# A hybrid SSD and gated-DeltaNet step: eight operand subtractions moved from VectorE to GpSimd, and the order of the convolution's taps turned round

## What was changed

The eight differences (four kinds, two column blocks) go from VectorE to GpSimd, where they stand between `sums_of(0)` and `last_sum(0)`; both of a kind are now counted one after the other in `T_made`, which changes the counts that the readers wait for. VectorE splits the first weights ahead of the scaling and takes the forms 1 and 6 in turn with nothing between. ScalarE splits the first weights before it takes form 0. In the steady part, the taps of tile 0 go before those of tile 1, from `j` of 1 (before, those of tile 1 went first, from `j` of 0), the first tap of both tiles follows in the next pair, the SiLU at the end of the convolution comes at `j` of 4 and 6 in place of 3 and 6, and the stores of the convolved tiles follow that order.

```diff
--- before.py
+++ after.py
@@ -269,7 +269,7 @@
             if f in (0, 1, 6):
                 eng.wait_ge(scaled.sem, scaled.at(2 * b + (f == 6), 1 if f == 0 else 2))
             else:
-                eng.wait_ge(T_made.sem, T_made.at({3: (0, 3), 4: (1, 4), 2: (2, 5), 5: (6, 7)}[f][b]))
+                eng.wait_ge(T_made.sem, T_made.at({3: (0, 2), 4: (1, 3), 2: (4, 5), 5: (6, 7)}[f][b]))
 
         def form_at(f, b):
 
@@ -341,8 +341,8 @@
                 if p < LASTP:
                     reload_rest(p)
                 if 0 < p <= CONV:
+                    store(0, p - 1)
                     store(1, p - 1)
-                    store(0, p - 1)
                 if p == 0:
                     sp.wait_ge(form_lo.sem, form_lo.at(13))
                     sp.dma_start(cw, d["conv_w"]).then_inc(consts_in.sems[0], 16)
@@ -646,15 +646,13 @@
                 if j == 5:
                     copy(p, 3)
                 split(slot(p, j) + 2)
-                if j == 6 and p < CONV:
-                    tap_first(1, p)
                 if 0 < p <= CONV:
-                    if j == 1:
-                        tap_first(0, p - 1)
-                    if j == 3:
+                    if j < 2:
+                        tap_first(j, p - 1)
+                    if j == 4:
+                        finish(0, p - 1)
+                    if j == 6:
                         finish(1, p - 1)
-                    if j == 6:
-                        finish(0, p - 1)
                 if p > CONV and j == 0:
                     finish(1, p - 1)
                     finish(0, p - 1)
@@ -666,9 +664,9 @@
             square(2)
             root(1)
             square(3)
+            split(0)
             form_half(0, 0)
             root(2)
-            split(0)
             root(3)
             act.wait_ge(zero.sem, zero.at(0))
             act.activation(spare[:, 1:2], spare[:, 0:1], ACT.Silu)
@@ -702,7 +700,7 @@
 
         @block.vector
         def _(dve):
-            prime(dve, eps_set, zero, folded, scaled, T_made, form_lo, w_lo, *joined, *tap, ev["zeroed"], ev["gathered"], ev["raw_done"],
+            prime(dve, eps_set, zero, folded, scaled, form_lo, w_lo, *joined, *tap, ev["zeroed"], ev["gathered"], ev["raw_done"],
                   ev["soft_done"], ev["adt_done"], ev["dt_done"], ev["eb1_done"], ev["beta_done"], ev["acc_done"], ev["last_done"],
                   ev["parts_done"], ev["rest_done"], ev["diff_done"], ev["be_done"], ev["ones_set"], ev["acct_done"])
             dve.memset(eps[:, :], EPS).then_inc(eps_set.sem, 1)
@@ -857,62 +855,27 @@
                     if j == at:
                         join(p, k, 0)
                         join(p, k, 1)
-                if 0 <= before < CONV and j < 6:
-                    next_tap(1 - j // 3, before, j % 3 + 1)
+                if 0 <= before < CONV and j:
+                    next_tap((j - 1) // 3, before, (j - 1) % 3 + 1)
                 gates(p, j)
-
-            top, bottom = slice(0, HK), slice(HK, KD)
-
-            def first_form(b):
-                dve.wait_ge(scaled.sem, scaled.at(2 * b + 1, 1))
-                if b == 0:
-                    dve.wait_ge(sq_used.sem, sq_used.at(3, 1))
-                dve.tensor_tensor(T1[b], x[:, top, columns(b, 1)], x[:, top, columns(b, 0)], ALU.subtract).then_inc(T_made.sem, 1)
-
-            def third_form(b):
-                second = columns(b, 1)
-                dve.wait_ge(scaled.sem, scaled.at(2 * b + 1, 2))
-                dve.wait_ge(T_made.sem, T_made.at(3 * b))
-                dve.tensor_tensor(x[:, top, second], x[:, bottom, second], x[:, top, second], ALU.subtract).then_inc(T_made.sem, 1)
-
-            def second_form(b):
-                second = columns(b, 1)
-                dve.wait_ge(form_lo.sem, form_lo.at(form_at(6, b)))
-                dve.wait_ge(T_made.sem, T_made.at(3 * b + 1))
-                dve.tensor_tensor(x[:, bottom, second], x[:, bottom, second], T1[b], ALU.subtract).then_inc(T_made.sem, 1)
-
-            def fourth_form(b):
-                dve.wait_ge(form_lo.sem, form_lo.at(form_at(1, b)))
-                dve.wait_ge(T_made.sem, T_made.at(3 * b + 2))
-                dve.tensor_tensor(x[:, bottom, columns(b, 0)], x[:, bottom, columns(b, 0)], x[:, bottom, columns(b, 1)],
-                                  ALU.subtract).then_inc(T_made.sem, 1)
 
             fold(0)
             fold(1)
+            split(0)
             dve.wait_ge(nw_in.sems[0], nw_in.at(0))
             scale(0)
             scale(1)
-            first_form(0)
-            third_form(0)
             form_half(0, 0)
-            split(0)
             scale(2)
             scale(3)
             form_half(0, 1)
             split(1)
             form(1)
-            form_half(6, 0)
-            second_form(0)
-            first_form(1)
-            third_form(1)
-            form_half(6, 1)
-            second_form(1)
+            form(6)
             split(2)
             form(2)
             split(3)
             form(3)
-            fourth_form(0)
-            fourth_form(1)
             split(4)
             form(4)
             split(5)
@@ -944,7 +907,7 @@
 
         @block.gpsimd
         def _(pool):
-            prime(pool, S_made, *old_put, *new_got, made)
+            prime(pool, S_made, T_made, *old_put, *new_got, made)
             pool.memset(ones[:, :], 1.0).then_inc(made.sem, 1)
 
             def sums_of(p):
@@ -982,6 +945,24 @@
                                      seqs(U[:, p % 2, u, :])[:, :, 4:7]).then_inc(new_got[u].sem, 1)
 
             sums_of(0)
+            top, bottom = slice(0, HK), slice(HK, KD)
+            for b in range(2):
+                first, second = columns(b, 0), columns(b, 1)
+                if b == 0:
+                    pool.wait_ge(sq_used.sem, sq_used.at(3, 1))
+                pool.wait_ge(scaled.sem, scaled.at(2 * b + 1, 1))
+                pool.tensor_tensor(T1[b], x[:, top, second], x[:, top, first], ALU.subtract).then_inc(T_made.sem, 1)
+                pool.wait_ge(scaled.sem, scaled.at(2 * b + 1, 2))
+                pool.tensor_tensor(x[:, top, second], x[:, bottom, second], x[:, top, second], ALU.subtract).then_inc(T_made.sem, 1)
+            for b in range(2):
+                pool.wait_ge(form_lo.sem, form_lo.at(form_at(6, b)))
+                pool.wait_ge(T_made.sem, T_made.at(2 * b + 1))
+                pool.tensor_tensor(x[:, bottom, columns(b, 1)], x[:, bottom, columns(b, 1)], T1[b], ALU.subtract).then_inc(T_made.sem, 1)
+            for b in range(2):
+                pool.wait_ge(form_lo.sem, form_lo.at(form_at(1, b)))
+                pool.wait_ge(T_made.sem, T_made.at(4 + b))
+                pool.tensor_tensor(x[:, bottom, columns(b, 0)], x[:, bottom, columns(b, 0)], x[:, bottom, columns(b, 1)],
+                                   ALU.subtract).then_inc(T_made.sem, 1)
             last_sum(0)
             for p in range(PAIRS):
                 if p < CONV:
```

## The program it belongs to

```python
h = rmsnorm(x, norm_w)
z, xbc, dt_raw, qkv, a_raw, b_raw, gate, mg_ssm, mg_gdn = split_cols(h @ w_in, IN_SIZES)
xbc, new_ssm_conv = causal_dwconv(xbc, s_ssm_conv, ssm_conv_w)
xbc = jax.nn.silu(xbc + ssm_conv_b)
...
qkv, new_gdn_conv = causal_dwconv(qkv, s_gdn_conv, gdn_conv_w)
qkv = jax.nn.silu(qkv)

def causal_dwconv(x, buf, w):
    width = w.shape[0]
    L = x.shape[1]
    xp = jnp.concatenate([buf.astype(x.dtype), x], axis=1)
    y = xp[:, 0:L] * w[0]
    for j in range(1, width):
        y = y + xp[:, j:j + L] * w[j]
    return y, xp[:, L:]
```

## Baseline

| | |
|---|---|
| time, median of 3 runs | 2995.81 us (2995.22 to 3000.42) |
| the profiled execution | 2995.22 us, its span 2993.4 us |
| TensorE busy | 2805.7 us (94%) |
| VectorE busy | 1763.3 us (59%) |
| ScalarE busy | 1229.7 us (41%) |
| GpSimd busy | 739.0 us (25%) |
| mean granted clock of TensorE | 0.967 |

### Profiler output for the unedited kernel

How to read it: one execution, slowest core, us unless ns; L and a number is a source line. 1 busy time by engine, 2 the same in 40 slices (tenths; PEclk the granted TensorE clock), 3 DMA queues, 4 the chain that set the end, 5 groups by cost and what they waited for, 6 DMA issues and landing times. The chain is left out here.

```text
span 2993.4 us, 53697 instructions
## 1 busy us (share of the span) xinstructions
PE 2805.7 (94%) x20048; PEld 2666.2 (89%) x20048; DVE 1763.3 (59%) x2885; ACT 1229.7 (41%) x2436; POOL 739.0 (25%) x718
## 2 busy tenths in 40 slices
PE   5999999999999899999998869998989999998998
PEld 5999999999999788788877359998889999998998
DVE  7788888734443688888886555553542323234453
ACT  4555545445344455555554343332421211113332
POOL 2555555422332324332432110000200000000100
PEclk8999999999999999999998769999999999999999
DMA  3233333423252233433336385644421112225543
GB/s 101 87 105 115 102 105 101 144 87 109 98 164 102 68 85 90 104 70 86 89 64 183 99 300 171 220 159 156 134 74 64 64 64 98 77 74 201 185 149 106
DMA packets 254358, 348.43 MB, mean 116 GB/s; under 512 B 156712, under 2 KB 177640, under 8 KB 254032
## 3 DMA queue, kind: packets, MB, share of 16 engines
q1 hardware_dynamic: 249168, 326.09, 35.2%
q0 software_dynamic: 4992, 19.69, 1.8%
HBM read 252.74 MB, written 93.00 MB: 116 GB/s over the span
## 5 line engine op out<-in xcount | busy, mean ns | idle before, releaser
L486 PE MATMUL pps<-h_hi,pwh 128*128 128x272 f32 (+1 forms) x2464 | 709.6, 288 | 21.1 <-DVE h_lo L730 9.9
L486 PE MATMUL pps<-h_lo,pwh 128*128 128x272 f32 (+1 forms) x2464 | 708.9, 288 | 0.0
L486 PE MATMUL pps<-h_hi,pwl 128*128 128x272 f32 (+1 forms) x2464 | 706.6, 287 | 0.0
L486 PEld LDWEIGHTS pps<-h_hi,pwh 128*128 128x128 f32 x2464 | 468.6, 190 | 23.3 <-DVE pwl L740 10.0
L486 PEld LDWEIGHTS pps<-h_lo,pwh 128*128 128x128 f32 x2464 | 467.2, 190 | 0.1
L486 PEld LDWEIGHTS pps<-h_hi,pwl 128*128 128x128 f32 x2464 | 467.3, 190 | 0.0
L2727 PE MATMUL u_ps<-f_hi,up_wh 128*128 128x352 f32 (+1 forms) x1056 | 342.7, 325 | 8.4 <-DVE up_wl L2719 8.4
L2727 PE MATMUL u_ps<-f_lo,up_wh 128*128 128x352 f32 (+1 forms) x1056 | 343.5, 325 | 0.0
L2727 PE MATMUL u_ps<-f_hi,up_wl 128*128 128x352 f32 (+1 forms) x1056 | 341.5, 323 | 0.0
L740 DVE TENSOR_TENSOR pwl<-pw,pwh 128x512 fp32r<-128x512 f32 x176 | 183.1, 1042 | 163.0 <-ACT pwh L552 162.7
L2727 PE MATMUL merge_ps<-merge_yh,merge_wh 128*128 128x352 f32 (+1 forms) x576 | 189.4, 329 | 22.7 <-DVE merge_wl L2719 20.9
(11 more groups left out here) (476 smaller groups left out, 5862.3 us busy)
## 6 DMA issues: line engine op xcount, KB each, us to landing
projected<-pO SPq DMA_DIRECT2D x88, 536.0 KB, 3.0
pw<-in_w_in SPq DMA_DIRECT2D x176, 256.0 KB, 3.0
merge_w<-in_w_out SPq DMA_DIRECT2D x72, 512.0 KB, 3.7
down_w<-in_w_down SPq DMA_DIRECT2D x48, 704.0 KB, 4.2
up_w<-in_w_up SPq DMA_DIRECT2D x44, 512.0 KB, 4.7
scan_chunk<-projected SPq DMA_DIRECT2D x5, 2496.0 KB, 11.8
wo_w<-in_w_o SPq DMA_DIRECT2D x24, 512.0 KB, 3.6
ffn<-uf SPq DMA_DIRECT2D x22, 529.0 KB, 3.5
```

Of the source, the lines that this page charges most:

```text
L486: ins = pe.matmul(out, l[s % RING][:, k, :], r[b][:, j, k, :], start=(begins and k == 0 and a == 0), stop=(k == HK - 1 and a == 2), skip_g ...
```

## Timing with the edit

Run time went up by 1.8%.

The changed kernel takes 3049.77 us (median of 4 runs, 3048.53 to 3052.91) against 2995.9 us for the kernel before (2995.22 to 3000.42): the ratio is 1.0178, with a 95% interval of 1.0161 to 1.0196. The range of the prediction ended at 3011 us. The profiled execution took 3052.59 us, with a span of 3050.8 us against 2993.4.

What follows compares the result with a forecast made beforehand. The start of the second pair (70.20 us) was taken as the bound, with TensorE full from then on; it would move to about 77.5 us, the steady part adding 0, so +7 us: 3003 us, range 2997 to 3011.

Steps and rivals of the forecast that it cites:

- the moved taps and stores: Steady part: the reordered taps and stores lie beside a full TensorE (299.78 of 300 us busy) and cost 0.
- The last difference: Start: the eight differences on GpSimd, from about 34 us and taking 31, end at about 65 us against 56.85.
- the first product start some 4 us earlier: Start: two subtractions no longer stand before the first product, gaining some 4 us, but that is given back.
- saw this for the scaling: Start: VectorE's scaling seems to shut GpSimd out; a sum begun under it took 4.74 us, ending 1.1 us behind it.
- a mean rate for the rest: Start: a difference on GpSimd takes 4.7 us contended (three) or about 3.4 us half contended (five), 2.7 us alone.
- The low parts that VectorE had left: Start: low parts of forms 3, 4 and 5 on VectorE end at about 70 us, against 62.81 before.
- The last term: Start: the convolution's constants and the second pair's start follow the low parts by 7.4 us as before, at about 77.5 us.

## Looking back

### Why the prediction was wrong

The change costs 54 us where 7 were forecast, and the main cause lies in a part that the prediction set at nothing.

**The main cause: the order of taps and SiLUs in the steady part.** The change turns the order of the convolution's taps round and moves the SiLUs behind them. The prediction said that the moved taps and stores lie beside a TensorE that is full, and gave them 0. This step failed. With only this reordering made, the kernel took 1.0135 times the time of before (3040.87 us). The reordering moves the last tap of a pair to the pair's last product and puts the SiLU that needs it right behind it, as the last work of ScalarE in the pair. ScalarE works in order, so the next pair's weights, join, first tap and copy stand behind a SiLU that stands behind VectorE. The trace shows ScalarE idle 4.97 us for that tap, then 5.3 us of handing to and fro before VectorE goes on, then 17.0 us of VectorE's work to the next last tap: a loop of 22.3 us, against the 20.7 us that TensorE needs for a pair. Over 24 pairs that is some 38 us. The test of this: with the reordering kept, but that one SiLU taken at `j` of 1 of the next pair, behind the copy of its first product, 1.35% of excess became 0.26% (3007.24 us).

Before, VectorE had a tap to do right behind the join at the pair's beginning, since ScalarE had made the first tap of that tile in the pair before; the last tap came one product earlier, and in a window of 500 us ScalarE waited 1.2 us for taps, and 137.4 us after the change. That TensorE was busy 299.78 of 300 us told that the other engines were not late. It did not tell how little they were early: VectorE was busy 408 of 500 us, 16.9 us of each 20.7, so less than 4 us of waits in series could be added. What had to be read was not TensorE's fill but the sum of VectorE's busy time in a pair and the waits that the new order puts between its instructions.

A narrower theory fell too: that the first tap standing ahead of a copy made TensorE wait. The wait of TensorE named this copy (21.5 us over 22 pairs), but with the copy ahead of the tap the kernel still took 1.0097 times before, and TensorE waited 19.6 us over 23 pairs for a join. Of the 1.6 us that a pair loses the copy was 0.5. The wait that the profile names is the last link of the loop, not the loop.

**The start: +12 us where 7 were forecast.** The changed start alone made 1.0047 times before, and the second pair began at 82.10 us instead of 70.20. The last difference was made at 64.99 us, where the prediction had 65, but that is luck: the differences began at 27.76 us and not at 34, and took 37.2 us and not 31.

- The prediction had the first product start some 4 us earlier. It started at 30.61 us against 29.36, 1.2 us later. The diff puts VectorE's low part of the first weights ahead of the scaling, and their high part comes from ScalarE behind its last squares, at 21.18 us. VectorE stood idle 6.83 us for it. This was there to be read in the diff and in the timeline before (the squares end at 21.4 us) and the prediction passed it over. With VectorE's part of this put back, the second pair's start came from 82.10 to 78.77 us, and the first product started at 25.96 us, 3.4 us earlier than in the kernel before, much as predicted. With the early split alone made in the kernel before, the second pair started 3.7 us later. Half of the wait is hidden: GpSimd's sums took 1.27 us each in it, undisturbed, and so did not slow VectorE later.
- The prediction took GpSimd to be slowed beside VectorE, to 4.7 us a difference three times and to some 3.4 us five times. This failed in kind. A difference took about 2.4 us where VectorE stood idle. The first took 5.08 us, and another 10.97 us: VectorE then worked without a gap from 39.88 to 48.5 us, and 2.35 us later the difference was done. It was not slowed but shut out for 8.6 us. The prediction saw this for the scaling and then used a mean rate for the rest.
- The low parts that VectorE had left were put at about 70 us and ended at 74.95 us. The prediction let only GpSimd lose time beside VectorE, and VectorE lost it too: one pair of low parts took 5.85 us beside the last differences, in place of 2.45, and the low part of one product's weights 2.94 us in place of 0.68. The last term, 7.4 us from there to the second pair, held: it was 7.3.

With VectorE's early split taken out, the differences on GpSimd cost 8.6 us at the second pair's start and 1.0028 times before in time. So of the parts this was the one whose size the prediction had nearly right (+7), though the mean rates behind it were not what happened.

### What to carry to other kernels

When work is reordered beside a full engine, follow one period of the two engines that serve it: if engine A's last work waits for B's, and B's next work waits for what A has queued behind it, the loop's length is the time that B works until A's last input is ready, plus every hand-over until B goes on, and it must be under the full engine's period. Put work that waits for another engine's newest result behind, not ahead of, the work that others wait for. Before work is moved to GpSimd, look at whether VectorE works there without gaps: in this kernel GpSimd was then not slower by some factor but could be stopped for many instructions, and VectorE could be stopped by it.

### What the runs showed of the hardware

VectorE and GpSimd excluded each other in this kernel, at times for far longer than one instruction. In the timeline of the kernel after, the second scaling took 7.79 us for eight instructions. Two of its first three took 2.71 and 2.74 us where the others took 0.48, while GpSimd worked on its first two differences back to back, until 35.47 us. This is the row of the scaling's instructions from 29.5 to 36 us (minimum, median, maximum in ns):

```profile
L720 DVE SCALAR_TENSOR_TENSOR merge_raw<-merge_raw,pnw,pO x3: 481/2706/2740, 30.4 to 35.7; 128x264 f32<-128x264 f32 x3
```

A few microseconds later it was GpSimd that waited, 8.6 us, while VectorE was busy with eleven instructions in a row. This is the window of that wait (length, then busy time and instruction count of TensorE, of its weight loads, of VectorE, ScalarE and GpSimd, then the granted clock, the share of the DMA engines and GB/s):

```profile
39.88:48.50 8.62, 5.86 (x26) 5.86 (x27) 8.62 (x11) 2.90 (x4) 8.62 (x1) 0.50 0.01 2
```

The Trainium skill, "SBUF — State Buffer", section "Who interferes with whom", says that VectorE with two inputs in SBUF contends with GpSimd's reads and that the shared pair of ports is an exclusive lock; its section "SBUF: two separate sides" says that whoever starts first holds the pair for a whole instruction. The trace agrees with the exclusion. Here the loser could wait for more than the one instruction: GpSimd did not come in between any two of the eleven. It was not always so. At 62.6 us VectorE began a low part of the weights without a gap, and it took 2.94 us in place of 0.68: the last difference went ahead of it and ended at 64.99 us, the low part at 65.53. What decides between the two is not shown by any run here. The wait shows as a long duration of the blocked instruction and not as idle time, so a busy share doesn't tell it.
